# A decoder step on eight cores: transposes of the sample stage through three PSUM banks, and the second norm's root applied behind the up-projection

## The diff under test

In the sample stage the transposes use three banks in turn, the third being the last bank of `ZP`; `page_logits` go round the other two. Use q waits for q - 3. The window's logits wait until page 1 is copied out, and later uses of the third bank wait until the window's maximum (`wm_ok`) is formed.

In the feed-forward stage the gains are loaded first. ScalarE takes each out- and down-projection result out of PSUM twice: squared into `SQ` and, times the gain, into `Z`; GpSimd only adds the squares, and does so for the second norm too. The up-projection's input is `X1` times the gain, without the root; the first four of its results are grown together, slice by slice (`grown_together`), and the sums of the second norm come behind them. The root enters when a result is taken out, now by VectorE: `max(0, result) * RS`. VectorE does the last norm in wide operations, and the result leaves in three stores, one of them issued by ScalarE.

```diff
+        def bank_of(q):
+            return (KP[0][:, :], KP[1][:, :], ZP[:, 1024:1536])[q % 3]
...
-                z = ZP[0:R, n % 3 * 512:n % 3 * 512 + CH]
+                z = ZP[0:R, n % 2 * 512:n % 2 * 512 + CH]
...
-                    if q >= 2:
-                        emptied(pe, q - 2)
-                    to = KP[q % 2]
+                    if q >= 3:
+                        emptied(pe, q - 3)
+                    if q % 3 == 2 and q > uses("page", 1)[-1][0]:
+                        pe.wait_ge(wm_ok, 1)
+                    to = bank_of(q)
...
-            for q, _ in uses("window", 0)[-2:]:
+            for q, _ in uses("window", 0)[-2:] + uses("page", 1)[-3:]:
                 emptied(pe, q)
...
-                if n < 3:
+                if n < 2:
                     pe.wait_ge(wm_ok, 1)
                 else:
-                    pe.wait_ge(g_ok, n - 2)
+                    pe.wait_ge(g_ok, n - 1)
...
+        PIECES = ((0, 4), (4, 6), (6, 8))
+        FIRST = 4
...
         def _(sp):
+            sp.dma_start(gains[:, :, :], A["gains"][:, 1:4, :]).then_inc(g_in, 16)
...
         def _(pool):
             for k in range(KD):
-                pool.wait_ge(z_ok, k + 1)
-                pool.tensor_tensor(SQ[:, k, :], Z[:, k, :], Z[:, k, :], ALU.mult).then_inc(q_ok, 1)
                 added(0, k)
+            for k in range(KD):
+                added(1, k)
             for f in range(KF):
                 pool.wait_ge(u_ok, f + 1)
                 pool.tensor_tensor(RT[f % 3][:, :], RT[f % 3][:, :], RT[f % 3][:, :], ALU.mult).then_inc(u2_ok, 1)
             for k in range(KD):
...
+                added(2, k)
...
             def out(n, k):
+                norm = 0 if n < KD else 2
                 done(act, n)
-                act.activation(Z[:, k, :], bank(n), ACT.Copy).then_inc(z_ok, 1)
+                act.activation(SQ[:, k, :], bank(n), ACT.Square).then_inc(q_ok, 1)
+                act.activation(Z[:, k, :], bank(n), ACT.Copy, scale=gains[:, norm, k:k + 1]).then_inc(z_ok, 1)
...
+            act.wait_ge(g_in, 16)
+            high(AHEAD)
+            for k in range(KD):
+                if k in (KD // 2, KD - GRP):
+                    high(OUTS + (k > KD // 2))
+                out(k, k)
             root(0)
             for k in range(KD):
                 act.wait_ge(x1_ok, k + 1)
+                act.activation(IH[:, k, :], X1[:, k, :], ACT.Copy, scale=gains[:, 1, k:k + 1]).then_inc(ih_ok, 1)
                 act.activation(SQ[:, k, :], X1[:, k, :], ACT.Square).then_inc(q1_ok, 1)
+            high(OUTS + FIRST // GRP)
             root(1)
...
             for f in range(KF):
                 if f % GRP == 0:
                     high(OUTS + f // GRP + AHEAD)
-                done(act, KD + f)
-                if f >= 3:
-                    act.wait_ge(ul_ok, f - 2)
-                act.activation(RT[f % 3][:, :], bank(KD + f), ACT.Relu).then_inc(u_ok, 1)
-                if f:
-                    hidden(f - 1)
-            hidden(KF - 1)
+                hidden(f)
...
         def _(dve):
+            for k in range(KD + 2):
                 if k < KD:
-                    normed(0, k, Z).then_inc(n_ok, 1)
+                    normed(k, k + 1).then_inc(n_ok, 1)
+                if 0 < k <= KD:
                     dve.wait_ge(n_ok, k)
                     dve.tensor_tensor(X1[:, k - 1, :], X1[:, k - 1, :], Z[:, k - 1, :], ALU.add).then_inc(x1_ok, 1)
+                if k > 1:
+                    dve.wait_ge(ih_ok, PARTS + k - 1)
+                    dve.scalar_tensor_tensor(out=IL[:, k - 2, :], in0=X1[:, k - 2, :], scalar=gains[:, 1, k - 2:k - 1],
+                                             in1=IH[:, k - 2, :].bitcast(F32), op0=ALU.mult, op1=ALU.subtract).then_inc(il_ok, 1)
+            low(OUTS + FIRST // GRP)
             dve.wait_ge(rs_ok, 2)
...
             for f in range(KF):
                 if f % GRP == 0:
                     low(OUTS + f // GRP + AHEAD)
-                dve.wait_ge(uh_ok, f + 1)
-                dve.tensor_tensor(UL[:, f, :], RT[f % 3][:, :], UH[:, f, :].bitcast(F32), ALU.subtract).then_inc(ul_ok, 1)
+                done(dve, KD + f)
+                if f >= 3:
+                    dve.wait_ge(ul_ok, f - 2)
+                dve.scalar_tensor_tensor(out=RT[f % 3][:, :], in0=bank(KD + f), scalar=0.0, in1=RS[:, :], op0=ALU.max, op1=ALU.mult).then_inc(u_ok, 1)
+                if f:
+                    hidden_low(f - 1)
+            hidden_low(KF - 1)
...
+            for a, e in ((0, 4), (4, KD)):
+                normed(a, e).then_inc(n_ok, 1)
+            for a, e in PIECES:
+                dve.wait_ge(n_ok, KD + 1 + (a > 0))
+                dve.tensor_tensor(Z[:, a:e, :], Z[:, a:e, :], X1[:, a:e, :], ALU.add).then_inc(y_ok, 1)
...
+            def grown_together():
+                w = BLK // KD
...
+                for k in range(KD):
+                    pe.wait_ge(il_ok, PARTS + k + 1)
+                    for n in range(KD, KD + FIRST):
...
+                        ins = product(bank(n), WH[b % RW][:, cols], WL[b % RW][:, cols], IH[:, k, :], IL[:, k, :], k == 0, k == KD - 1)
...
                     total(0, 0)
                     total(0, KD - 1)
-                    for k in range(KD):
-                        total(1, k)
+                    grown_together()
+                    total(1, 0)
+                    total(1, KD - 1)
```

More of the change, by code:

```diff
@@ L1922, in empty @@
                     eng.wait_ge(kp_ps, q + 1)
-                    for to, of in out_of_turns(what, i, j, KP[q % 2][:, :]):
+                    for to, of in out_of_turns(what, i, j, bank_of(q)):
                         ins = copy(to, of)
@@ L2342, in _ @@
             pe.wait_ge(wv_in, 48)
+            for q, _ in uses("softmax", 0)[-2:]:
+                emptied(pe, q)
             for j in range(TL + 1):
@@ L2456, in _ @@
                 if b == 3:
-                    sp.dma_start(gains[:, :, :], A["gains"][:, 1:4, :]).then_inc(g_in, 16)
                     sp.dma_start(X1[:, :, 0:OWN], A["x_turned"][SEQ // OWN - 1]).then_inc(x_in, 16)
                     sp.dma_start(X1[:, :, OWN:MINE], A["xs_turned"]).then_inc(x_in, 16)
[L2460 to L2466, removed]
+            for i in (0, 2):
+                a, e = PIECES[i]
+                sp.wait_ge(y_ok, i + 1)
+                sp.dma_start(O["yT"][a:e].rearrange("k p t -> p k t"), Z[:, a:e, :]).then_inc(y_out, 16)
+            sp.wait_ge(y_out, 16 * len(PIECES))
         @block.gpsimd
@@ L2474, in added @@
                 if 0 < k < KD - 1:
[L2475 removed]
+                    if n == 1:
+                        pool.wait_ge(q1_ok, k + 1)
+                    else:
+                        pool.wait_ge(q_ok, KD * (n // 2) + k + 1)
                     if k > 1:
@@ L2556, in _ @@
             root(2)
+            a, e = PIECES[1]
+            act.wait_ge(y_ok, 2)
+            act.dma_start(O["yT"][a:e].rearrange("k p t -> p k t"), Z[:, a:e, :]).then_inc(y_out, 16)
         @block.vector
@@ L2564, in low, with normed @@
                     dve.tensor_tensor(WL[b % RW][:, :], WR[b % RW][:, :], WH[b % RW][:, :].bitcast(F32), ALU.subtract).then_inc(wl_ok, 1)
-            def normed(n, k, x):
-                return dve.scalar_tensor_tensor(out=Z[:, k, :], in0=x[:, k, :], scalar=gains[:, n, k:k + 1], in1=RS[:, :], op0=ALU.mult, op1=ALU.mult)
+            def normed(a, e):
+                return dve.tensor_tensor(Z[:, a:e, :], Z[:, a:e, :], RS[:, None, :].broadcast_to([P, e - a, MINE]), ALU.mult)
             for n in range(PARTS):
@@ L2573, in _ @@
                 dve.tensor_tensor(IL[:, ks, :], Y[:, ks, :], IH[:, ks, :].bitcast(F32), ALU.subtract).then_inc(il_ok, 1)
-            for b in range(1, OUTS + AHEAD):
+            for b in range(1, OUTS + FIRST // GRP):
                 low(b)
@@ L2602, in _ @@
             dve.wait_ge(rs_ok, 3)
-            dve.wait_ge(q_ok, 2 * KD)
-            for k in range(KD - LAST_BY_POOL + 1):
-                if k < KD - LAST_BY_POOL:
-                    normed(2, k, Z).then_inc(n_ok, 1)
-                if k:
-                    dve.wait_ge(n_ok, KD + k)
-                    dve.tensor_tensor(Z[:, k - 1, :], Z[:, k - 1, :], X1[:, k - 1, :], ALU.add).then_inc(y_ok, 1)
+            dve.wait_ge(z_ok, 2 * KD)
+            for a, e in ((0, 4), (4, KD)):
[3 more added lines that the diff above has]
+                dve.tensor_tensor(Z[:, a:e, :], Z[:, a:e, :], X1[:, a:e, :], ALU.add).then_inc(y_ok, 1)
         @block.tensor
@@ L2628, in grown @@
                 ins.then_inc(mm_ok, 1)
+            def grown_together():
+                w = BLK // KD
+                for b in range(OUTS, OUTS + FIRST // GRP):
+                    pe.wait_ge(wl_ok, b)
+                for k in range(KD):
+                    pe.wait_ge(il_ok, PARTS + k + 1)
+                    for n in range(KD, KD + FIRST):
+                        b, a = n // GRP, n % GRP * P
+                        if k == 0:
```

(11 more changed lines are left out.)

30 lines of the change are left out of this document (10 added, 20 removed).

## What the kernel has to compute

```python
h = rmsnorm(x, g_pre_mix)                       # D = 1024
q, k, v, ... = split(h @ w_in)                  # mLSTM 4 heads, windowed 6 heads, stick-breaking 6 heads
y = concat(mlstm(...), dilated_window(...), stick_breaking(...))
x = x + rmsnorm(y @ w_out, g_post_mix)
u = relu(rmsnorm(x, g_pre_mlp) @ w_up)          # 1024 -> 4096
x = x + rmsnorm((u * u) @ w_down, g_post_mlp)   # 4096 -> 1024
# rmsnorm(x, g) = x * rsqrt(mean(x * x) + 1e-6) * g
# a sample's attention also reads 2048 cached window rows and 4096 paged rows (32 pages of 128, by a page table)
```

## Where the time went without the edit

| | us |
|---|---|
| median of three runs (lowest) | 974.14 (973.77) |
| profiled execution | 974.57 |
| its longest span (core 7; the others 955.9 to 968.2) | 972.6 |
| TensorE busy on core 7 | 876.6 (90%) |
| VectorE, ScalarE, GpSimd busy | 423.8 (44%), 372.9 (38%), 199.9 (21%) |

### Profiler output for the unedited kernel

The page is one execution under the profiler, slowest core; times in us unless marked ns, Lnnn a source line. Parts: engine busy times, 40 slices in busy tenths (PEclk is TensorE's granted clock), DMA queues, the critical chain, the costliest instruction groups (busy, mean ns, idle before and its releaser), DMA issues. The chain is left out here.

```text
span 972.6 us, 15513 instructions; the slowest of 8 cores (955.9 to 972.6 us)
## 1 busy us (share of the span) xinstructions
PE 876.6 (90%) x6277; PEld 813.2 (84%) x6277; DVE 423.8 (44%) x722; ACT 372.9 (38%) x630; POOL 199.9 (21%) x249
## 2 busy tenths in 40 slices
PE   5999999999999998998669998966888699999994
PEld 4999889998799998998549997844568599999994
DVE  4443133102532004105369884656554556563322
ACT  6663121310213114114267753445444455543320
POOL 2882000000000000000256650021205122210113
PEclk8999999999999999999559999978789699999998
DMA  8632424534256236436899804657218055554421
GB/s 213 190 93 97 122 87 138 175 102 117 68 138 188 81 118 197 94 126 191 211 253 230 174 1 94 228 168 288 110 62 287 1 174 179 190 194 175 173 88 45
DMA packets 84111, 142.50 MB, mean 147 GB/s; under 512 B 30598, under 2 KB 69608, under 8 KB 75336
## 3 DMA queue, kind: packets, MB, share of 16 engines
q1 hardware_dynamic: 73960, 117.88, 41.4%
q0 software_dynamic: 1616, 16.25, 4.9%
q10 hardware_dynamic: 8464, 7.38, 2.7%
HBM read 112.25 MB, written 35.50 MB: 152 GB/s over the span
## 5 line engine op out<-in xcount | busy, mean ns | idle before, releaser
L865 PE MATMUL pj_PP<-pj_WH,pj_XHf 128*128 128x384 f32 (+2 forms) x448 | 143.8, 321 | 10.9 <-DVE pj_XLf L642 10.8
L866 PE MATMUL pj_PP<-pj_WL,pj_XHf 128*128 128x384 f32 (+2 forms) x448 | 141.2, 315 | 0.0
L867 PE MATMUL pj_PP<-pj_WH,pj_XLf 128*128 128x384 f32 (+2 forms) x448 | 140.9, 314 | 0.0
L2564 DVE TENSOR_TENSOR ml_WL<-ml_WR,ml_WH 128x2048 fp32r<-128x2048 f32 x35 | 80.8, 2308 | 53.4 <-ACT ml_WH L2508 53.4
L865 PEld LDWEIGHTS pj_PP<-pj_WH,pj_XHf 128*128 128x128 f32 x448 | 86.7, 194 | 13.7 <-DVE pj_WL L635 8.6
L2614 PE MATMUL ml_PP<-ml_IH,ml_WH 128*128 128x264 f32 x320 | 93.0, 290 | 5.6 <-DVE ml_IL L2573 3.0
L2615 PE MATMUL ml_PP<-ml_IL,ml_WH 128*128 128x264 f32 x320 | 91.9, 287 | 0.0
L2616 PE MATMUL ml_PP<-ml_IH,ml_WL 128*128 128x264 f32 x320 | 91.9, 287 | 0.0
L635 DVE SCALAR_TENSOR_TENSOR pj_WL<-pj_WR,pj_g_pre,pj_WH 128x384 fp32r<-128x384 f32 (+2 forms) x72 | 36.5, 571 | 117.2 <-ACT pj_WH L515 108.6
L866 PEld LDWEIGHTS pj_PP<-pj_WL,pj_XHf 128*128 128x128 f32 x448 | 87.1, 194 | 0.0
L867 PEld LDWEIGHTS pj_PP<-pj_WH,pj_XLf 128*128 128x128 f32 x448 | 86.9, 194 | 0.0
(11 more groups left out here) (431 smaller groups left out, 1996.0 us busy)
## 6 DMA issues: line engine op xcount, KB each, us to landing
ml_WR<-in_w_up SPq DMA_DIRECT2D x16, 1024.0 KB, 4.9
ml_WR<-in_w_down SPq DMA_DIRECT2D x16, 1024.0 KB, 4.9
pj_XRf<-in_x_turned ACTq DMA_DIRECT2D x6, 1024.0 KB, 7.6
pb_K<-scratch_kX SPq DMA_DIRECT2D x12, 512.0 KB, 10.2
scratch_kX<-pj_KH SPq DMA_DIRECT2D x18, 256.0 KB, 2.7
scratch_kX<-pj_KL SPq DMA_DIRECT2D x18, 256.0 KB, 3.9
pc_K<-scratch_kX SPq DMA_DIRECT2D x8, 512.0 KB, 18.2
ml_WR<-in_w_out SPq DMA_DIRECT2D x4, 1024.0 KB, 9.4
```

The costliest lines, as they stand in the source:

```text
L865: pe.matmul(out, tokens(XH, *x), hi, start=(k == 0), stop=False)
L866: pe.matmul(out, tokens(XH, *x), lo, start=False, stop=False)
L867: return pe.matmul(out, tokens(XL, *x), hi, start=False, stop=(k == KD - 1))
L2564: dve.tensor_tensor(WL[b % RW][:, :], WR[b % RW][:, :], WH[b % RW][:, :].bitcast(F32), ALU.subtract).then_inc(wl_ok, 1)
```

## Timing with the edit

The edit saved 1.4% of the run time.

The changed kernel takes **961.44 us** (958.36 to 964.79) against 973.95 in the runs beside it: ratio **0.9857, interval 0.9825 to 0.9889**. That is 1.4% less. The forecast was 964.5, with a range of 957 to 975.

A forecast was written before the change was run, and what follows sets the result against it. Bound: a chain of hand-overs in the sample stage, TensorE's products before and after the feed-forward hole. From 974.57, less 2.55, 2.2 and 5.2, gives 964.6; less 0.43, 964.2, called 964.5; range 957 to 975.

The forecast's parts named there:

- Step 1: Between out-projection and up-projection: with GpSimd's squares gone, the first up-projection product starts 15.7 us earlier.
- the hole: Stretch from the last out-projection result copied to the first up-projection product, 749.6 to 770.0 us, TensorE busy 8.58 of 20.4.
- Step 2: Start of the up-projection: four results grown together, 11.6 us plus 1.7 for low clock; they end 16.8 us earlier.
- Step 3: Up-projection loop: a closed round through the engines' queues, 6.5 us per pair, leaves 2.55 of the 16.8 us.
- round: Up-projection: closed path through VectorE's, GpSimd's and ScalarE's queues per two results, taken as 6.5 us; TensorE needs 5.80.
- Step 4: Tail behind the last product: square on ScalarE, wide VectorE operations, 0.5 lost on the last store; 2.2 us stay.
- Step 5: Sample stage: the third bank removes copy waits page by page, 5.2 us in all (2.2 to 7.3).
- the window's upper bound: Sample stage, window: 0.5 us expected, up to 1.5 if steadier work raises the clock earlier.
- the round binds: Up-projection rival claimed the opposite: the round does not bind, TensorE paces all, 950.7 us; chance 0.10.
- evictions are not held up: Up-projection rival claimed the opposite: GpSimd holds up evictions too, round 6.91, time 970.3 us; chance 0.13.
- no slower round: Up-projection rival claimed a slower one: `hidden_low` wins the lock each time, round 7.3, time 976.2 us; chance 0.08.
- the third bank gives a great deal: Sample-stage rival claimed the opposite: the third bank gives nothing, each page's end held by other work, 969.5 us; chance 0.09.

## Review

### Where the prediction held and where it missed

- **Step 1, the hole: the mechanism held, its term for GpSimd's additions did not.** Where they are out of the way the hole is 4.05 us; the forecast's, from the same mark, was 4.3 (754.3 less the end of the last copy, 749.99). But "0 to 0.5" for an addition that meets the split was 0 to 4.0: up to 2.2 for the addition itself, and the rest because both sum products then stood behind it, at a clock of 0.50: 2.13 us, where core 3 had 0.39 of them behind the last copy. On core 1 the late block put another 2.4 on the out-projection. I counted one split fewer and didn't ask when the two that remain run.
- **Step 2** held: the four results take 13.2 to 14.1 us (forecast 11.6 + 1.7 = 13.3), and the first eviction starts 6.10 us behind their end, as worked out. (TensorE's stop before 724.5, given as over 3 us, was 2.95.)
- **Step 3** held in its mechanism, and nearly in its size: round 6.34 against 6.5 (6.45 by its parts; `hidden` starts 0.1 earlier than worked out, and all behind it with it). Over 15 rounds that is 2.4 us better. The end of the first down-projection result was put too early by about 2 us: TensorE still had products to do behind the last `hidden_low`. From the last out-projection copy to the last product the medians went from 206.64 to 205.99: of the hole's 13 us 0.65 stayed, where I had 2.55.
- **Step 4** held: 2.8 instead of 2.2. VectorE's five operations took 4.84 (forecast 4.85); the 0.5 for the last store was not lost.
- **Step 5 was sized at half.** By page (medians, difference of the end of each page's last copy or the next page's first): page 0 1.5 (forecast 0.5), window 1.2 (0.5), page 1 1.4 (1.1), page 2 with the short turns behind it 3.25 (1.5), page 3 1.3 (1.6), the rest 1.4 (0). In the pages themselves one wait less was about right (page 2 alone gave 1.2, page 3 1.3); pages 0 and 1 and the window gave 2.0 more than I had. The larger miss is the clock: but for the window's upper bound I left it where it was, and put the stretch behind page 3 at nothing. The two stretches in which it rose gave 2.1 and 1.4 us. The window, which I put at a clock of 0.5, had 0.69 before and 0.72 now (medians).
- **The sum** landed 3 us high, and that it was so near is in part luck: two errors had opposite signs. The sample stage gave 5 more than forecast (10 on the median); hole and out-projection took up to 6 on the slowest core. The rivals fell: the round binds, evictions are not held up, no slower round, and the third bank gives a great deal.

### What to carry to other kernels

When work moves between engines, write down each engine's queue order for one turn of the loop and look for a closed path through the queues; its length sets the pace even if no engine in it is full (here VectorE, ScalarE and GpSimd were idle for 41, 58 and 78% of it), and one moved line can shorten it below TensorE's need (here `low` behind both evictions: 12.5 us). When a buffer removes waits of TensorE, look at its granted clock in the stretches behind them too: a third of the sample stage's gain lay there. And an operation on GpSimd that ends a chain should not be in the way of a long two-input VectorE operation whose start hangs on a transfer.

### What was not expected of the hardware

- An addition of 264 columns on GpSimd took 2.13 to 2.60 us, instead of 0.75, when a VectorE split of 2048 columns was under way.
- Third bank and clock: TensorE's granted clock over the sample stage was 0.78 before, 0.86 with the third bank, and 0.80 with the third bank but two turns of lead (medians of the cores). In the stretch shown the same 218 products took 12.23 us at 0.91 and 10.98 at 1.00.
- Two sum products took 2.13 us at a clock of 0.50, after 5.22 us without work, and 1.16 at 1.00, after 0.39.
- The 1 MB transfer of the first up-projection block, issued 4.1 us after the first feed-forward product on core 1 and 2.6 us after it on core 3, let its `high` start 21.5 and 14.6 us after that product; over the 64 profiles it was 13.9 to 22.2.
